# First tiles of input and first quarter units of weights loaded and split in turn

### What is the reference?

```python
h = rms_norm(x, norm_mix_g[l])                 # x: 512 x 2048
proj = h @ w_in[l]                             # the first block in the stream: kc, vc (512 columns)
(q_n, kc, vc, ksl, vsl, kw, vw, g_n, q_d, k_d, v_d, g_m) = jnp.split(proj, SPLIT_POINTS, axis=-1)
k_cmp = compress_blocks(groups(kc, G), cmp_pe_k[l], cmp_w1_k[l], cmp_w2_k[l])
...
x = x + mixed
h = rms_norm(x, norm_ff_g[l])
a, b = jnp.split(h @ w_ff_in[l], 2, axis=-1)
x = x + (jax.nn.silu(a) * b) @ w_ff_out[l]
return rms_norm(x, norm_final_g)
```

### Which lines change?

The first half unit of weights is loaded as two quarters, each 128 x 512, behind an input tile each: `cols`, input tile 0, quarter 0, input tile 1, quarter 1. ScalarE and VectorE work on them in that order, ahead of the split of half 1, and TensorE waits for each quarter by itself. The three software loads (`tab`, `oh`, `cst`) wait until input tile 1 has landed. The warm-up has 19 matmuls for 14.

```diff
--- before.py
+++ after.py
@@ -53,7 +53,7 @@
 LATE = 3
 HL = 2
 LEAD = 1
-WARM_UP = 14
+WARM_UP = 19
 GN = 3 * NH
 BROW = 576
 GCOL = {"mix": 0, "ff": KT, "final": 2 * KT, "head": 3 * KT, "lam": 3 * KT + 8, "pe": 3 * KT + 12}
@@ -102,7 +102,7 @@
 OWN_NO = {b: n for n, b in enumerate(OWNED)}
 TAKEN_NO = {b: n for n, b in enumerate(b for b in OWNED if b[0] in ("Q", "G", "VD", "UN", "UD", "O"))}
 X_TILES = [slice(0, 1), slice(1, 2), slice(2, 4), slice(4, 8), slice(8, 12), slice(12, 16)]
-H_TILES = {0: (0,), 1: (1, 2), 2: (3,), 4: (4,), 6: (5,)}
+H_TILES = {1: (2,), 2: (3,), 4: (4,), 6: (5,)}
 TILES = 2 * PAIRS
 KV_END = LAST["KT", DH - 1]
 TILES_OF = {"UN": NH, "UD": 2 * DH, "FO": FT}
@@ -357,8 +357,9 @@
 
         w_landed = [sem(f"w_landed{n}") for n in range(RAW)]
         hi_ready, lo_ready, half_done = sem("hi_ready"), sem("lo_ready"), sem("half_done")
+        first_hi, first_lo = sem("first_hi"), sem("first_lo")
         x_landed = [sem(f"x_landed{n}") for n in range(len(X_TILES))]
-        half_landed, late_landed = sem("half_landed"), [sem(f"late_landed{n}") for n in range(2 * LATE)]
+        quarter_landed, late_landed = [sem(f"quarter_landed{n}") for n in range(2)], [sem(f"late_landed{n}") for n in range(2 * LATE)]
         nat_landed = [sem(f"nat_landed{n}") for n in range(3)]
         own_landed, cols_landed, cst_landed = sem("own_landed"), sem("cols_landed"), sem("cst_landed")
         wg_landed, w2_landed, tab_landed, oh_landed = sem("wg_landed"), sem("w2_landed"), sem("tab_landed"), sem("oh_landed")
@@ -424,10 +425,11 @@
                 t = X_TILES[n]
                 sp.dma_start(x_t[:, t, :], x_turned[:, t, :]).then_inc(x_landed[n], 16)
 
-            sp.dma_start(raw[0][:, 0:HALF], stream[0][:, 0:HALF]).then_inc(half_landed, 16)
             sp.dma_start(cols[:, :], cols_in).then_inc(cols_landed, 16)
-            x_tiles(0)
-            x_tiles(1)
+            for n in range(2):
+                x_tiles(n)
+                c = slice(n * COLS, (n + 1) * COLS)
+                sp.dma_start(raw[0][:, c], stream[0][:, c]).then_inc(quarter_landed[n], 16)
             x_tiles(2)
             sp.dma_start(raw[0][:, HALF:UNIT], stream[0][:, HALF:UNIT]).then_inc(w_landed[0], 16)
             x_tiles(3)
@@ -454,6 +456,7 @@
 
         @block.gpsimd
         def _(pool):
+            pool.wait_ge(x_landed[1], 16)
             pool.dma_start(tab[0:BUCKETS, :], table).then_inc(tab_landed, 16)
             pool.dma_start(oh[:, :], onehot).then_inc(oh_landed, 16)
             pool.dma_start(cst[:, :, :], consts).then_inc(cst_landed, 16)
@@ -488,6 +491,8 @@
                 kind = b[0]
                 for a in range(2):
                     kt = 2 * part + a
+                    if b == KV[0] and kt == 1:
+                        pe.wait_ge(lo_ready, 1)
                     if b == KV[0]:
                         pe.wait_ge(h_lo_ready, kt + 1)
                     for n in range(4):
@@ -781,7 +786,9 @@
                 mm(misc[:, 0:P], ones[:, :], ones[:, :], start=True, stop=True)
             for half, (b, part) in enumerate(HALF_OF):
                 u = half // 2
-                if half in SPLIT_NO:
+                if half == 0:
+                    pe.wait_ge(first_lo, 1)
+                elif half in SPLIT_NO:
                     pe.wait_ge(lo_ready, SPLIT_NO[half] + 1)
                 elif u >= UNITS - LATE:
                     pe.wait_ge(late_landed[half - HALVES + 2 * LATE], 16)
@@ -816,15 +823,18 @@
 
             def hi(half):
                 u = half // 2
-                if half == 0:
-                    act.wait_ge(half_landed, 16)
-                elif half == 1 or half % 2 == 0:
+                if half % 2 == 0 or half == 1:
                     act.wait_ge(w_landed[u % RAW], 16 * (u // RAW + 1))
                 n = SPLIT_NO[half]
                 if n >= HL:
                     act.wait_ge(half_done, SPLIT[n - HL] + 1)
                 c = half % 2 * HALF
                 A(w_hi[n % HL][:, :], raw[u % RAW][:, c:c + HALF], ACT.Copy).then_inc(hi_ready, 1)
+
+            def first_quarters(n):
+                act.wait_ge(quarter_landed[n], 16)
+                c = slice(n * COLS, (n + 1) * COLS)
+                A(w_hi[0][:, c], raw[0][:, c], ACT.Copy).then_inc(first_hi, 1)
 
             def h_tiles(n):
                 act.wait_ge(x_landed[n], 16)
@@ -988,8 +998,10 @@
                      "sigmoid": sigmoid_step, "O_square": o_square_step, "ff_rstd": ff_rstd_step, "FA": silu_step,
                      "FO_square": end_square_step, "sqrt_table": sqrt_table_step, "end_root": end_root_step}
 
-            hi(0)
             act.wait_ge(cols_landed, 16)
+            for n in range(2):
+                h_tiles(n)
+                first_quarters(n)
             for half in range(STEPS):
                 for n in H_TILES.get(half, ()):
                     h_tiles(n)
@@ -1015,7 +1027,7 @@
 
             def lo(half):
                 n = SPLIT_NO[half]
-                v.wait_ge(hi_ready, n + 1)
+                v.wait_ge(hi_ready, n)
                 c = half % 2 * HALF
                 V.tensor_tensor(w_lo[n % HL][:, :], raw[half // 2 % RAW][:, c:c + HALF], w_hi[n % HL][:, :].bitcast(F32),
                                 ALU.subtract).then_inc(lo_ready, 1)
@@ -1261,7 +1273,11 @@
             g = GCOL["head"]
             V.tensor_scalar(hg[:, :], cols[:, g:g + 2 * DH], 1.0 - LAM_INIT, None, ALU.mult).then_inc(hg_ready, 1)
             v.wait_ge(hg_ready, 1)
-            lo(0)
+            for n, ready in enumerate((first_lo, lo_ready)):
+                h_tiles(n)
+                v.wait_ge(first_hi, n + 1)
+                c = slice(n * COLS, (n + 1) * COLS)
+                V.tensor_tensor(w_lo[0][:, c], raw[0][:, c], w_hi[0][:, c].bitcast(F32), ALU.subtract).then_inc(ready, 1)
             for half in range(STEPS):
                 for n in H_TILES.get(half, ()):
                     h_tiles(n)
```

### What does the profiler show before the change?

The page is one execution under the profiler, slowest core; times in us unless marked ns, Lnnn a source line. Parts: engine busy times, 40 slices in busy tenths (PEclk is TensorE's granted clock), DMA queues, the critical chain, the costliest instruction groups (busy, mean ns, idle before and its releaser), DMA issues.

```text
span 940.1 us, 8828 instructions; the slowest of 8 cores (929.8 to 940.1 us)
## 1 busy us (share of the span) xinstructions
PE 783.4 (83%) x3840; PEld 402.8 (43%) x3840; DVE 140.7 (15%) x264; ACT 148.6 (16%) x250; POOL 7.7 (1%) x17
## 2 busy tenths in 40 slices
PE   5999999999999999998877767777766777676766
PEld 4766776777667455554322212222222222221222
DVE  2444232112212232312010200000000000000001
ACT  2372121121111332312100100000000000000000
POOL 1000010000000000000000000000000000000000
PEclk7999999999999999999989999999999999999998
DMA  8996497657677667999999999999999999999993
GB/s 256 335 318 227 178 223 269 262 185 245 208 255 274 229 238 265 314 340 343 342 331 341 343 342 337 341 338 339 338 343 335 337 342 338 336 338 339 346 326 148
DMA packets 39846, 279.38 MB, mean 297 GB/s; under 512 B 4659, under 2 KB 4659, under 8 KB 7168
## 3 DMA queue, kind: packets, MB, share of 16 engines
q1 hardware_dynamic: 38592, 273.76, 85.5%
q0 software_dynamic: 1216, 5.06, 2.0%
HBM read 278.22 MB, written 0.58 MB: 297 GB/s over the span
## 4 chain that ended last, share of the span: by engine, by line
PE 49%; DMA 47%; ACT 1%; DVE 1%; issue 0%; SPq 0%; DVEq 0%
DMA raw<-in_stream 47%; PE ob L566 17%; PE acc L501 13%; PE misc L680 5%; PE acc L528 3%; PE tw L651 3%; PE acc L546 2%; PE ob L513 2%; PE acc L751 1%; PE acc L719 1%; ACT x_nat L838 1%; PE ob L558 1%; PE acc L705 0%; PE acc L692 0%; PE acc L737 0%; DVE sums L1221 0%
## 5 line engine op out<-in xcount | busy, mean ns | idle before, releaser
L566 PE MATMUL ob<-raw,xg 128*64 128x512 f32 x704 | 174.0, 607 | 79.8 <-DMA raw<-in_stream 79.6
L566 PEld LDWEIGHTS ob<-raw,xg 128*64 128x64 f32 x704 | 41.0, 135 | 194.0 <-DMA raw<-in_stream 154.0
L566 PE MATMUL ob<-raw,fu 128*64 128x512 f32 x352 | 87.2, 613 | 37.8 <-DMA raw<-in_stream 37.6
L566 PE MATMUL ob<-raw,own_f 128*64 128x512 f32 x384 | 93.0, 605 | 0.0
L651 PEld LDWEIGHTS tw<-cst,tw_in 128*128 128x128 f32 x424 | 52.6, 194 | 41.2 <-issue 39.6
L566 PEld LDWEIGHTS ob<-raw,fu 128*64 128x64 f32 x352 | 21.2, 137 | 97.8 <-DMA raw<-in_stream 76.0
L651 PE MATMUL tw<-cst,tw_in 128*128 128x64 f32 x424 | 60.2, 285 | 0.7 <-ACT tw_in L883 0.7
L501 PE MATMUL acc<-h_hi,w_lo 128*128 128x512 f32 x128 | 52.2, 408 | 8.4 <-DVE h_lo L1027 8.4
L501 PE MATMUL acc<-h_hi,w_hi 128*128 128x512 f32 x128 | 50.8, 397 | 0.0
L501 PE MATMUL acc<-h_lo,w_hi 128*128 128x512 f32 x128 | 50.8, 397 | 0.0
L827 ACT ACTIVATE w_hi<-raw 128x1024 fp32r<-128x1024 f32 x32 | 33.4, 1053 | 93.9 <-PE acc L501 77.7
(11 more groups left out here) (184 smaller groups left out, 679.7 us busy)
## 6 DMA issues: line engine op xcount, KB each, us to landing
raw<-in_stream SPq DMA_DIRECT2D x248, 1024.0 KB, 16.0
raw<-in_stream SPq DMA_DIRECT2D x8, 512.0 KB, 12.9
x_nat<-in_x_rows SPq DMA_DIRECT2D x2, 2048.0 KB, 38.0
x_t<-in_x_turned SPq DMA_DIRECT2D x3, 1024.0 KB, 21.7
bias<-bias_d POOLq DMA_DIRECT2D x4, 512.0 KB, 21.0
own_nat<-in_own_rows POOLq DMA_DIRECT2D x1, 1024.0 KB, 11.5
gain_row<-in_mix_gain POOLq DMA_DIRECT2D x1, 1024.0 KB, 6.2
x_t<-in_x_turned SPq DMA_DIRECT2D x2, 256.0 KB, 9.9
```

The costliest lines, as they stand in the source:

```text
L566: t = mm(ob[OWN_NO[b] % 2][rows, :], left[:, kt, :], w[:, a * COLS:(a + 1) * COLS], start=kt < 2, stop=kt >= TILES_OF.get(b[0], KT) - 2)
```

### How long did it take before?

| | before |
|---|---|
| time, median of three runs | 944.72 us (943.51 to 1003.78) |
| the profiled execution: its time, its span on the slowest core | 942.09 us, 940.1 us |
| spans of the eight cores | 929.8 to 940.1 us |
| TensorE busy, share of the span | 783.4 us, 83% |
| chain that ended last, share of the span | TensorE 49%, DMA 47% |
| TensorE clock granted, 12 to 18, 18 to 24, 24 to 47 us | 0.70, 0.72, 1.00 |
| DMA busy share and GB/s, 0 to 6, 6 to 12, 12 to 18 us | 0.56 and 85, 0.96 and 245, 1.04 and 383 |
| DMA busy share and GB/s, 94 to 188 and 450 to 940 us | 0.71 and 233, 0.97 and 330 |

### What was expected?

TensorE, busy from about 29 us, was taken as the bound, so tile 4's start counted; gains of 0.7 and up to 0.5 us against a possible 1.5 us slow stretch gave about 1 us faster: 943.4 us, range 939.5 to 946.5 us.

### Faster or slower?

New time over old: 1.0187, so slower.

The kernel got slower. Its median is 960.67 us (957.9 to 960.92, 4 runs; a fifth execution took 961.41 us) against 944.12 us (941.92 to 1003.78) of the kernel before, a ratio of 1.0187 with a 95% interval of 1.0162 to 1.0212.

A forecast was written before the change was run, and what follows sets the result against it.

The forecast's parts named there:

- The step that failed: From about 29 us to the attention TensorE is busy without a break, so a microsecond won at 29 us reaches the end.
- The sum: Whole kernel: between 1.2 us faster and 0.8 us slower, likeliest about 1 us faster.
- tile 0 "at about 10 us": First real matmul, waiting until 12.75 us for input tile 0 behind 512 KB of weights, was to start at about 10 us.
- the wait in the middle of the first half unit: Tile 1's wait until 19.29 us for its input split behind half 1; was to go, tile 1 right behind tile 0.
- Tile 2: Forecast to start at about 19 us, after half 1 landed and was split, where it started at about 23.6 us.
- The cap by the bytes ahead of the second unit: Second unit lands at 25.44 us, its bytes ahead only reordered; tile 4 gains about 0.7 us, plus up to 0.5 us.
- the forecast 28.4: Second unit's split and first low part of input end near 28.4 us, while TensorE got there at 29.08 us.
- The new slow stretch behind a gap: TensorE idles some 2 us ahead of tile 4; matmuls then take 0.8 us for 0.39, which could cost about 1.5 us.
- The forecast gain of about 1 us: At the kernel's end: likeliest about 1 us faster, since on some cores the second unit should land earlier.
- "The longer warm-up costs nothing": At the start: the longer warm-up costs nothing but does not bridge the gap ahead of tile 4.

### Why was the prediction wrong?

The forecast was 943.4 us, within 939.5 to 946.5 us; measured were 960.67 us. Point by point:

- **The step that failed** is the first one: that from about 29 us to the attention TensorE goes on at the pace of now, busy without a break, so that all that counts is when the first tile of the second 1 MB unit of weights (tile 4) starts. It took the clock of 1.00 in the profile before for a given, and priced a slow stretch at about 1.5 us. After the change TensorE was busy there as forecast, but it was granted 0.81 for about 159 us on two to three of the four pairs of cores in each execution, from 15 us on in the profiled one. This is called a hold below. Two matmuls that follow each other stand 0.262 us apart in it for 0.227. By an estimate that makes 159 x (1 - 0.227 / 0.262) = 21 us on a held core, against terms of 0.5 to 1.5 us in the sum.
- **The main cause of the measured time**, shown: in each of 11 executions of the changed kernel (5 in the first comparison, 6 in a second one of the same two kernels) at least one pair of cores was held, and the time is that of the slowest core. In the second comparison the slower core of a held pair took 959.7 us and that of a pair not held 937.3 us, in the same executions of one program. The kernel before was held in 1 of 11 executions there, and took 963.22 us in it, and in none of 4 in the first comparison by their times of 941.92 to 944.72 us. So the change made no new effect; it turned a rare one into one of nearly every execution. Of the pairs 12 of 20 and 10 of 24 were held; by an estimate that takes pairs to be held independently of each other, an execution without any would come 3 to 12 times in 100.
- **Which part does it** is open. The longer warm-up is not needed: with the warm-up alone put back to 14 matmuls, all 4 executions that took less than 975 us and 8 of their 16 pairs were held (962.41 us), for 3 of 7 and 3 of 28 with the kernel before on the same chip. The new order is not needed either, as these 3 show: the kernel before with 30 warm-up matmuls was held in 6 of 6 executions and 10 of 24 pairs (962.8 us). Both parts add TensorE work, or bring it forward, in the first 20 us. That this is what sets it off was only argued: four runs meant to test it fell on a chip where nearly nothing was held, the kernel before included (0 of 25), so the trigger stays open. A drift of the chip isn't excluded as part of it: the three held executions of the kernel before are the first three on record. Open is also whether the changed kernel would be held on such a chip.
- **The sum** didn't quite give its own forecast: 1.2 us faster to 0.8 us slower than 944.72 us is 943.5 to 945.5 us, and 943.4 us lies just outside. Beside a miss of 17 us this is nothing.
- **The start itself** was sized about right at its first moment: tile 0 "at about 10 us" was 10.3 to 11.0 us, and the wait in the middle of the first half unit went. Tile 2 was put at about 19 us, from the old landing of the second half of the unit; that half landed sooner (split at 12.8 to 14.6 us for 12.8 to 16.5), and on the slowest core tile 2 started at 16.96 us. The cap by the bytes ahead of the second unit was off too. It forecast the split of that unit at 25.44 us less 0.5 us at most; the latest core split it at 23.3 us, and tile 4 started at 24.3 to 26.4 us for the forecast 28.4. What moved is who is served first: before, one core of each pair had the unit at 20.6 to 21.7 us and the other at 24.9 to 25.4 us, after the change all at 21.1 to 23.3 us. The mean over the cores went from 23.2 to 22.3 us.
- **The new slow stretch behind a gap** was foreseen in kind: on cores 1, 3 and 6 TensorE idled 2.8 us ahead of tile 4, and some 3.4 us at half clock followed, between 26 and 31 us. On the other five, idle for 1.2 to 2.1 us there, the clock didn't fall.
- **The forecast gain of about 1 us** did not reach the end: in the second comparison the slower core of a pair not held took 937.3 us with and without the change. Some of it was still there a third of the way in. The first matmul of the group `acc<-w_lo,a_hi` came at 347.69 us on the latest core that was not held (core 6), for 348.88 us on core 5 before; the earliest stood at 344.34 and 343.95 us:

```profile
348.88 0.50 PE L546 MATMUL acc<-w_lo,a_hi 128*128 128x512 f32 x1
```

```profile
347.69 0.50 PE L551 MATMUL acc<-w_lo,a_hi 128*128 128x512 f32 x1
```

  From there to its end a core took 585 to 591 us before and, not held, 588 to 592 us after, so a gain of this size is lost in that spread; what makes the spread isn't shown. The 20 us of a hold are not lost in it: held cores took 589 us from the same matmul on. On the chip with hardly any holds the new order with no warm-up had a ratio of 0.9994 (0.9981 to 1.0007), and with 14 warm-up matmuls and the software loads at the start 1.0023 (1.0008 to 1.0037). With TensorE's first real matmul put off to 15.92 us the kernel was 0.47% slower.
- **"The longer warm-up costs nothing"** isn't borne out as a statement on risk, and isn't refuted by itself. With 19 matmuls for 14 in the kernel before 4 of 5 executions and 5 of 20 pairs were held (961.29 us), for 3 of 7 and 3 of 28 without, which chance can give. With 30 they were 6 of 6 and 10 of 24, which chance gives less easily.

### What carries over to other kernels?

Look at the spans and granted clocks of all cores in several executions before you trust a sum of microseconds at the start: a kernel whose unchanged form takes 942 us in most executions and 960 us in a few has a second outcome some 20 times larger than a gain of 1 us, and a change can move how often it comes. Count the outcomes, and keep the kernel before beside each run on the same chip, since chips differed by 0.2 to 0.5% in time (medians of the kernel before of 941.19 and 938.86 us on two of them, and 941.77 to 943.4 us where it was not held on the third) and from 0 of 25 to 3 of 7 in holds. Work put on TensorE only to keep its clock up should be tried without it as well.

### What did the runs show of the hardware?

- In a hold the granted clock is at a third level, 0.81, beside 0.50 (1.2 GHz) and 1.00 (2.4 GHz). It began at 15 to 74 us and ended 158 to 162 us later on each of the ten held pairs of the profiled executions (15 to 174 us in the changed kernel, 37 to 200 us in its second comparison, 74 to 233 us in the new order with 24 warm-up matmuls, 27 to 186 us in the kernel before with 19). Each ended with TensorE 100% busy. It fell on both cores of a pair within 0.3 us, and often left the other pair of the same die at 1.00. The Trainium skill, "TensorE: Matmul & The Clock Gate", section "Seeing it yourself", tells of a peak-current limiter that takes a whole die to 13/16 of the clock soon after a third core of it starts dense matmuls, and holds it while the load lasts. The level agrees with the 0.81 here. The rest doesn't: in the second comparison cores 4 and 5 were held and 6 and 7 of the same die were not; the hold ended with TensorE 100% busy; and in the kernel before all eight cores were busy for 297 to 298 of the 300 us from 24 to 324 us, at 1.00. The measurement decides.
- The granted clock can read 1.00 while the engine runs at half of it. With the new order and no warm-up the profile shows 1.00 from 6 to 24 us on core 3, and yet its first matmuls there take 0.63 us and stand 0.43 us apart, as those of the kernel before do at a granted 0.50, for 0.39 and 0.23:

```profile
10.68 0.77 PE L506 MATMUL acc<-h_hi,w_lo 128*128 128x512 f32 x1 [10.68 <-DVE w_lo L1280]
11.24 0.63 PE L506 MATMUL acc<-h_lo,w_hi 128*128 128x512 f32 x1
```

  The durations of like matmuls are the surer sign.
- That half-clock start cost nothing that shows at the end: 938.1 us with the new order and no warm-up, against 938.86 us of the kernel before with 14. The two differ in the order of the loads as well.
- The first loads of two cores of a pair don't come in step: 3.8 to 4.3 us lay between the splits of the second unit on the two cores of each pair before, 0.9 to 2.1 us with the loads in turn.
